# A two-layer diffusion backbone with expert retrieval: half of each unit's v rows read among the next unit's u rows in the last pass

## The edit

In units 6, 7 and 8 the first 32 of the 64 v steps (two rows each) stay behind `gelu`, with `choice` of the next tile beside them. The other 32, and `fin` behind them, are merged into the u steps of the next unit. The queries of the second tile, which stood beside the v rows of unit 6, go beside the last u rows of unit 6, behind that tile's attention.

```diff
@@ def plan():
-                6: attention(3, 1), 7: attention(3, 2) + queries(3, 2), 8: attention(3, 3) + queries(3, 3)}
+                6: attention(3, 1) + queries(3, 1), 7: attention(3, 2) + queries(3, 2), 8: attention(3, 3) + queries(3, 3)}
...
-                6: queries(3, 1) + choice(3, 1), 7: choice(3, 2), 8: choice(3, 3),
+                6: choice(3, 1), 7: choice(3, 2), 8: choice(3, 3),
...
+    kept = {6: NCV // 2, 7: NCV // 2, 8: NCV // 2}
     for u in range(NU):
         out += alone(ahead.get(u, []))
         rest = [(("u", u, c), 1) for c in range(NCU)]
         if u in entry:
             steps, rest = chosen_and_read(*entry[u])
             out += steps
+        if u - 1 in kept:
+            last = [(("v", u - 1, c), 1) for c in range(kept[u - 1], NCV)] + [(("fin", u - 1), 0)]
+            rest = spread_pairs(rest, last)
         out += spread(rest, beside_u.get(u, []), dense.get(u, 1.0))
         out.append(("gelu", u))
-        out += spread([(("v", u, c), 1) for c in range(NCV)], beside_v[u], dense.get(u, 1.0))
-        out.append(("fin", u))
+        n = kept.get(u, NCV)
+        out += spread([(("v", u, c), 1) for c in range(n)], beside_v[u], dense.get(u, 1.0))
+        if u not in kept:
+            out.append(("fin", u))
```

## What the kernel has to compute

```python
def peer(h, w_q, sub_keys, u, v):
    ...
    def block(xb):                                   # 128 tokens
        q = (xb @ w_q).astype(jnp.float32).reshape(TOK_BLOCK, PEER_HEADS, 2, PEER_DQ // 2)
        s1 = jnp.einsum('thd,hkd->thk', q[:, :, 0], k1)
        s2 = jnp.einsum('thd,hkd->thk', q[:, :, 1], k2)
        v1, i1 = lax.top_k(s1, PEER_TOPK)
        v2, i2 = lax.top_k(s2, PEER_TOPK)
        ...
        best_s, best_pos = lax.top_k(cand_s, PEER_TOPK)
        idx = jnp.take_along_axis(cand_i, best_pos, axis=-1)
        gate = jax.nn.softmax(best_s, axis=-1)
        ue = u[idx]
        act = jax.nn.gelu(jnp.einsum('td,thkd->thk', xb, ue).astype(jnp.float32), approximate=False)
        ve = v[idx]
        return jnp.einsum('thk,thkd->td', (gate * act).astype(xb.dtype), ve)
...
    x = x + gate1 * mix
    h2 = rmsnorm(x, P['norm_ffn'][l]) * (1 + scale2) + shift2
    x = x + gate2 * peer(h2, P['peer_wq'][l], P['peer_keys'][l], P['peer_u'][l], P['peer_v'][l])
```

## Baseline

| | before |
|---|---|
| time, median of 3 runs | 5164.89 us (5142.37 to 5166.87) |
| profiled execution, its own time | 5181.3 us |
| its span | 5178.6 us |
| TensorE busy | 3134.1 us (61%) |
| VectorE busy | 2887.4 us (56%) |
| GpSimd busy | 2861.2 us (55%) |
| read from HBM | 1604.63 MB, mean 311 GB/s |
| granted TensorE clock, mean | 0.785 |

### Its profile

How to read it: one execution, slowest core, us unless ns; L and a number is a source line. 1 busy time by engine, 2 the same in 40 slices (tenths; PEclk the granted TensorE clock), 3 DMA queues, 4 the chain that set the end, 5 groups by cost and what they waited for, 6 DMA issues and landing times. The chain is left out here.

```text
span 5178.6 us, 51332 instructions
## 1 busy us (share of the span) xinstructions
PE 3134.1 (61%) x18926; PEld 1935.0 (37%) x18926; DVE 2887.4 (56%) x7102; ACT 596.4 (12%) x1287; POOL 2861.2 (55%) x2565
## 2 busy tenths in 40 slices
PE   6759677702867778447596753780286566556036
PEld 5546534602525544344173342350152431431001
DVE  1249762288156762755776469108816871882840
ACT  2210112200102111100011010310010100100000
POOL 0027552066455645744676666446655766766775
PEclk9679797755885689668898985895589589689569
DMA  6469783377998989988999997797798999999998
GB/s 213 154 204 343 258 306 140 104 259 263 341 387 308 342 325 368 345 323 329 337 397 360 334 349 267 248 365 259 261 347 340 349 394 367 330 406 367 344 375 339
DMA packets 447639, 1611.54 MB, mean 311 GB/s; under 512 B 55328, under 2 KB 57760, under 8 KB 445600
## 3 DMA queue, kind: packets, MB, share of 16 engines
q0 software_dynamic: 368640, 1342.34, 70.0%
q1 hardware_dynamic: 78752, 265.93, 14.1%
HBM read 1604.63 MB, written 3.44 MB: 311 GB/s over the span
## 5 line engine op out<-in xcount | busy, mean ns | idle before, releaser
L627 POOL DMA_INDIRECT ring<-in_peer_u,eidx x1280 | 1618.6, 1265 | 1306.4 <-DVE eidx L1457 594.9
L627 POOL DMA_INDIRECT ring<-in_peer_v,eidxT x1280 | 1242.3, 971 | 991.0 <-PE acc L914 553.9
L1481 DVE CUSTOM_DVE_ANT_0 ring<-ring,h 128x1024 f32<-128x1024 f32 x1280 | 1521.2, 1224 | 220.8 <-DMA ring<-in_peer_u,eidx 181.9
L914 PE MATMUL acc<-ring,wz 128*32 128x512 f32 x5120 | 1118.3, 641 | 280.8 <-DMA ring<-in_peer_v,eidxT 212.7
L914 PEld LDWEIGHTS acc<-ring,wz 128*32 128x32 f32 x5120 | 260.2, 115 | 958.3 <-issue 935.3
L867 PE MATMUL pp<-hT,wring 128*128 128x128 f32 x2560 | 353.8, 299 | 123.0 <-DMA wring<-in_w_q 89.9
L867 PEld LDWEIGHTS pp<-hT,wring 128*128 128x128 f32 x2560 | 331.0, 210 | 167.9 <-DMA wring<-in_w_q 101.0
L669 PE MATMUL tb<-ident,lat 128*128 128x128 f32 (+1 forms) x412 | 102.9, 397 | 442.6 <-DVE lat L1463 230.1
L711 PE MATMUL pp<-wring,hT 128*128 128x128 f32 (+1 forms) x2240 | 274.2, 284 | 37.3 <-DMA wring<-in_w_in 16.9
L711 PEld LDWEIGHTS pp<-wring,hT 128*128 128x128 f32 x2240 | 266.5, 199 | 55.2 <-DMA wring<-in_w_in 21.0
L839 PE MATMUL tb<-U,lat 128*128 128x64 f32 x672 | 150.3, 399 | 190.1 <-ACT lat L954 180.0
(11 more groups left out here) (196 smaller groups left out, 3325.5 us busy)
## 6 DMA issues: line engine op xcount, KB each, us to landing
wring<-in_w_q SPq DMA_DIRECT2D x160, 512.0 KB
wring<-in_w_in SPq DMA_DIRECT2D x125, 512.0 KB
wring<-in_w_ada SPq DMA_DIRECT2D x96, 512.0 KB
wring<-in_w_out SPq DMA_DIRECT2D x80, 512.0 KB
ring<-in_peer_u,eidx POOLq DMA_INDIRECT x1280
ring<-in_peer_v,eidxT POOLq DMA_INDIRECT x1280
wkvb<-in_keys SPq DMA_DIRECT2D x5, 1024.0 KB
wqb<-in_wqb SPq DMA_DIRECT2D x4, 1152.0 KB
```

What stands on the lines that cost most here:

```text
L627: pool.indirect_dma_start(ring[:, n % GR, :], None, A[table], bass.IndirectOffsetOnAxis(ap=rows, axis=0),).then_inc(s_g[n % GR], 16)
L914: ins = nc.tensor.matmul(acc[32 * q:32 * q + 32, half * 512:(half + 1) * 512], wz[:, at:at + 32], row[:, half * 512:(half + 1) * 512], sta ...
L1481: v.tensor_tensor_reduce(rows, rows, h2[:, u % 2, :], 1.0, 0.0, ALU.mult, ALU.add, dot[:, n:n + 1])\
```

## Expected

The stream of gathers through one ring was taken to set the last pass's pace, with GpSimd's issue as floor of merged stretches. Gain 56 us less loss 49 us left 7 us; leaning to faster, 5150 us, range 5085 to 5220 us.

## On the chip

The kernel now needs 1.2% more time.

The kernel became slower: 5221.14 us (5194.38 to 5258.57) against 5159.97 us, the median of the two kernels over ten runs each. The ratio is 1.0121, 95% interval 1.0084 to 1.0157. The profiled execution spans 5218.6 us, against 5178.6 us before.

The account below looks back on a forecast made before the run.

Parts of the forecast that it names:

- The loss: Unit 6: tile 1's queries nearly bare, 80 us, less 31 us back in its v rows; net loss 49 us.
- the first gathers of v may run on under the queries: Unit 6: v gathers may start while the queries run; reason to lean a little to faster, 5150 us.
- the gain of the merging: Last pass: u rows sharing time with v rows save about 24 us at two merged stretches, perhaps 8 at the third: 56 us.
- 8 us at the third: Merged stretch without attention and queries beside it: perhaps 8 us saved.
- the term of 285 us: Merged stretch of 128 u and 64 v rows: estimated 285 us with remaining waiting, against 309 us before.
- GpSimd's issue as the floor of the whole stretch: Merged stretch: 1.53 us a u row and 1.18 us a v row need at least 272 us of GpSimd.
- The thought behind the gain: Last pass: u rows, where VectorE is loaded, can share time with v rows, where TensorE is.
- The rival that I named: Merged stretches: TensorE's attention chain holds up rows, no gain, 49 us lost, 5214 us; slower by over 0.5% had chance 0.29.

## Review

### Why the prediction was wrong

The main cause of the slower time is the move of the second tile's queries beside the last u rows of unit 6, where they delay unit 6's `gelu`, the step that turns a unit's dot products into weights and ahead of which none of its v rows can be summed. With that move alone, unit 6 took 54.7 us longer (87.4 us more up to its gelu, 32.7 us less in its v stretch), and the kernel 5213.06 us against 5179.2 us, ratio 1.0067. With the merging alone (units 7 and 8, queries as before) the kernel took 5158.93 us, ratio 0.9986, no difference that can be measured. The whole change had a ratio of 1.0121. The interval of the move alone (1.0027 to 1.0106) overlaps that of the whole change (1.0084 to 1.0157), so the whole times do not exclude a smaller second part. In the stretches of the last pass the whole change lost 53 us: 56 us from the start of unit 6 to gelu 7, and -3 us from there to the end. The first part is well beyond the scatter: it took 707 us before, 712 us with the merging alone, and 762 to 773 us in all five executions with the queries moved.

- The loss was forecast nearly right. The prediction put 80 us on the queries without cover and 31 us of relief in unit 6's v stretch, 49 us net. Measured with the whole change: 88.8 us, and 32.5 us back up to gelu 7, 56 us net. The 32 u rows left over were done early, VectorE then stood idle for 42.2 us, and gelu waited in ScalarE's order behind the copies of the query projection and the scores. The forecast leaned to faster because the first gathers of v may run on under the queries; ten did, as many as the ring has buffers, and then GpSimd stood for 40 us. So the rate was 193 GB/s in the 156 us from the end of the choice to gelu; the v stretch that used to cover these queries ran at 367 GB/s.

- The step that failed is the gain of the merging. The prediction took 309 us for a u stretch and half a v stretch before and 285 us for them merged, 24 us gained twice, and 8 us at the third, 56 us in all. Measured against the move alone, the three periods from one unit's gelu to the next one's (units 6 to 9) gained 0, 1 and 8 us. With the merging alone, the two periods that it touches lost 5 us and gained 6 us. So the third stretch came out near its forecast, which was a guess and lies within the scatter of such a stretch, and the two with attention and queries beside them gained nothing.

- In those two the term of 285 us was mis-sized: the merged stretches took 316 and 313 us. The sum had GpSimd's issue as the floor of the whole stretch, 272 us, and 13 us for all waiting; the transfers, though named, had no term in it. In the stretch of 313 us GpSimd was busy for 223 us and had 56 us of gaps of its own, 280 us, near the 272 us. It waited 27 us more, 17 us of it for buffers that TensorE had not given back; the remaining 6 us are not accounted for.

- That stretch has two parts with different limits. While attention stood beside the rows (144 us), GpSimd issued nearly without a pause, at 342 GB/s. While the queries' weights were read (156 us), the rate stood at 413 to 421 GB/s for about four fifths of the time, with a dip of some 30 us around the queries' norm, and 16 of the 17 us of waits fall there. This is the level at which the rate flattened with additional reads beside the gathers too, and before the change these weights had been read beside u rows alone at 419 GB/s over 108 us: that part had no room for v rows. All 116 MB of the stretch at 420 GB/s would be 276 us by my estimate, so neither floor alone gives 313 us; they bind one after the other. That the transfers set the pace of the second part is read from the trace; no run changed it. `fin` now also stands between the last v row and gelu, and VectorE waited 7.9 us for its gate, which TensorE makes after the scores; before, `fin` stood ahead of u rows whose gathers were already on their way.

- The thought behind the gain, that a u stretch and a v stretch are slow because one engine is loaded while the other rests, held for little. All gathers pass GpSimd, merged or not: 1.43 us each in a pure v stretch, 1.48 us in a pure u stretch, 1.38 us in the last merged stretch, of which 0.94 us and a gap of 0.30 us are the least that the trace shows. In that last stretch none of three changes shortened it (364.8 us from gelu to gelu): with half the bytes a row it took 379.0 us, at 181 GB/s; with the dot products cut to a quarter the issue fell to 0.94 us, but GpSimd stopped 34 us for something that the trace doesn't name, 373.5 us; with 12.6 MB of other reads beside it, 371.2 us. So its pace is that of the gather path, which merging does not shorten. These three runs touched the last merged stretch only; each ran once, and the growth by 6 to 14 us is in part scatter, as the stretch before grew by 2 to 6 us in them untouched.

- The rival that I named, merged stretches that gain nothing and a time of 5214 us, is what happened at two of the three stretches, and the time was 5221 us, 1 us beyond the range. Its mechanism, TensorE's attention chain holding up v rows and the u rows behind them in the ring, is not what the trace shows: in the part of the 313 us stretch that has attention beside the rows, GpSimd waited 1.1 us for TensorE's buffers (5.0 us in that of the 316 us stretch). The 15.6 us of such waits behind it fall beside the queries, and at three of the four longest TensorE had itself been idle for 4 to 8 us, waiting for v rows to land. With the other reads beside the last merged stretch, where no attention stands, such waits came to 9.3 us. So the time that the rival named came out close by luck. The rival should have had the larger chance all the same: the loss came from work laid bare, the gain from a floor of one engine.

My first explanation after the result, that the transfers alone are the bound because the DMA share stood at 0.95 to 0.98, fell as well for the last merged stretch: with 12.6 MB of other reads beside it the same stretch moved 411 GB/s. In the two others the trace speaks for it in the part with the queries' weights, at 398 and 400 GB/s on the mean and some 420 GB/s most of the time.

### What to carry to other kernels

Before two streams are interleaved, look for the resource that both pass, here the gathers' issue, and compare the time a piece takes in either stream (1.43 and 1.48 us) with the floor of that resource; if both stand near it, interleaving can save only the rest. Do it part by part, with the transfers beside the issue: one part of a stretch can be held by one of them and the next part by the other, and then the floors add up to more than either floor of the whole. A floor is not a forecast: the waits of the stretches that are merged come along unless something shown takes them away. When preparation is moved earlier to make room, see what still runs beside it and which in-order list its last copies share with the step that releases the next stream; moving ScalarE's gelu ahead of them was not tried.

### What the runs showed of the hardware

- A DMA share near 1 is no proof that the transfers are full: the merged stretch with a share of 0.98 and 372 GB/s took 12.6 MB more in 6 us more time, at 411 GB/s, and half the bytes lowered the share to 0.61 without shortening it. What flattened was the rate, at 418 to 421 GB/s and a share of 1.02 to 1.03: in long runs of slices beside the extra reads, and over 108 us of the kernel before (419 GB/s). The Trainium skill (DMA: Bandwidth & Descriptors, Specifications) gives about 358 GB/s as the HBM limit of a core; the same page of the Trainium skill adds under its measured bandwidths that this is a core's share when both cores of a pair stream. This kernel runs on one core and moved 411 GB/s, more than that share; no run here shows the case of two.

- VectorE's dot products lengthen GpSimd's issue of a gather: 1046 and 1054 ns beside dot products of 1.23 us, 940 and 944 ns when these were cut to 0.43 us. The Trainium skill (SBUF — State Buffer, Who interferes with whom) says that a VectorE instruction with two SBUF inputs contends with a GpSimd instruction that reads SBUF; the dot product has two such inputs, and the trace agrees in the direction, though it doesn't show the port. The same section of the Trainium skill infers that building a DMA's descriptors needs the write interface, which an instruction like `tensor_tensor` leaves free, so that it would not be slowed. Here the gathers' issue was longer by 0.11 us beside the dot products, and the measurement decides.

- With half rows the issue became longer, not shorter: 1217 ns for a u gather, against 1046 ns with whole rows and 999 to 1105 ns in the three executions that merge the same whole rows beside full dot products. Why was not tried.
